# A two-mixer decoder layer: q|k and y transposed by DMA, and a step reordered around two PSUM banks

### What does this kernel compute?

```python
def hybrid_layer(x, c, positions, w_ada, b_ada, g_pre, w_in, gmlp_ln_g, gmlp_ws, gmlp_bs, ret_gn_g, w_out, g_post):
    mod = jnp.einsum('bd,de->be', jax.nn.silu(c), w_ada) + b_ada
    shift, scale, gate = jnp.split(mod, 3, axis=-1)
    h = rmsnorm(x, g_pre) * (1.0 + scale[:, None, :]) + shift[:, None, :]
    proj = jnp.einsum('bsd,de->bse', h, w_in)                    # 1024 -> 7 x 512
    gu, gv, gg, rq, rk, rv, rg = jnp.split(proj, PROJ_SPLITS, axis=-1)
    y_gmlp = gmlp_branch(gu, gv, gg, gmlp_ln_g, gmlp_ws, gmlp_bs)
    y_ret = retention_branch(rq, rk, rv, rg, positions, ret_gn_g)
    y = jnp.concatenate([y_gmlp, y_ret], axis=-1)
    y = rmsnorm(jnp.einsum('bsm,md->bsd', y, w_out), g_post)     # z = y @ w_out
    return x + gate[:, None, :] * y
# gmlp_branch, per 128-position chunk: gu * (tril(ws) @ LayerNorm(gv) + b) * silu(gg)
# retention_branch, 4 heads of 128, per chunk: rotary q, k; scores = (q k^T) * decay mask;
#   o = scores v + q state; state = decay * state + k^T v; GroupNorm(o) * silu(rg)
```

### What was edited?

From step 3 on, the transposes of the rotated q|k and of y are DMA transposes that SyncE issues (SBUF to SBUF); TensorE's eight blocks and ScalarE's copy remain only for the first two chunks and the last one of q|k and for the last one of y. TensorE's step goes gate v, scores, kv, v, o, then q|k; before it went q|k's transpose, gate v, q|k, scores, kv, v, o. On VectorE the mask and z's product of the step before come ahead of gate v's sums, the state follows them, and the rotary products come behind the sums of o. On GpSimd the residual sum of the step before moves to directly behind `lnr`, and `rs` ahead of `gnr`. Z's squares are summed in two halves, each when its bank is finished. The out store of a chunk is issued one step later.

```diff
+            def qk_transpose(g):
+                e.wait_ge(s_["pool_rot"], g + 1)
+                e.wait_ge(s_["pe_o"], g)
+                e.dma_start_transpose(out=qkT[:].rearrange("p (k t) -> p k t", k=8), in_=qk[g % 2][:]).then_inc(d_["qkT"], 16)
+
+            def y_transpose(c):
+                e.wait_ge(s_["dve_yg"], c + 1)
+                e.wait_ge(s_["pool_yr"], c + 1)
+                if c >= 3:
+                    e.wait_ge(s_["pe_z"], 2 * (c - 2))
+                e.dma_start_transpose(out=yT[c % 3][:].rearrange("p (k t) -> p k t", k=8), in_=y[c % 2][:]).then_inc(d_[f"yT{c % 3}"], 16)
...
-            for s in range(2, G + LO):
-                if s >= N0 and s + 5 < G:
+            for s in range(N0, G + LO + 1):
+                if s + 5 < G:
                     front(s + 5)
+                c = s - LO - 1
+                if c >= 0:
+                    if c < G - LO:
+                        e.wait_ge(s_["pool_res"], c + 1)
+                    else:
+                        e.wait_ge(s_["dve_res"], c - (G - LO) + 1)
+                    e.dma_start(out=out_d[c * 128:(c + 1) * 128, :], in_=xb[c % 3][:]).then_inc(d_[f"o{c % 3}"], 16)
                 if s - 2 < G:
                     c = s - 2
                     if c >= 3:
                         e.wait_ge(d_[f"o{c % 3}"], 16 * (c // 3))
                     load(xb[c % 3][:], x_d[c * 128:(c + 1) * 128, :], f"xb{c % 3}")
...
+                if s < G - 1:
+                    qk_transpose(s)
+                if s - 1 < G - 1:
+                    y_transpose(s - 1)
...
         # GpSimd's step
-            for s in range(N0, G + LO):
+            for s in range(N0, G + LO + 1):
                 g, c = s - 1, s - LO
                 if s < G:
                     lnr_(s)
+                if 0 <= c - 1 < G - LO:
+                    res(c - 1)
+                if g < G and has_state(g):
+                    state(g)
+                if s < G:
                     ln(s)
+                if s + 3 < G:
+                    rs(s + 3)
                 if g < G:
-                    if has_state(g):
-                        state(g)
                     gnr_(g)
                 if s < G:
                     rot(s)
                 if g < G:
                     yr(g)
-                if s + 3 < G:
-                    rs(s + 3)
                 if 0 <= c < G:
                     zr_(c)
-                    if c < G - LO:
-                        res(c)
...
         # TensorE's step
-                qk_transpose(g)
...
                 project(b_gv(s), s, O_GV, "pe_gv")
...
+                scores(g)
+                if has_state(g):
+                    e.wait_ge(s_["dve_hT"], s + 1)
+                    kv(g)
...
+                project(b_v(s), s, O_RV, "pe_v")
+                e.wait_ge(s_["act_on"], g)
...
+                o_(g)
...
                 qk_(s)
-                scores(g)
-                if has_state(g):
-                    e.wait_ge(s_["act_yT"], s - 1)
-                    kv(g)
...
-                project(b_v(s), s, O_RV, "pe_v")
-                e.wait_ge(s_["act_on"], g)
...
-                o_(g)
...
-                y_transpose(s - 1)
...
         # VectorE's step
+                if s > N0 and s < G:
+                    ug_yg(s - 1)
+                if g < G:
+                    mask(g)
+                if c >= 1:
+                    zt(c - 1)
...
+                if s < G:
+                    gv_stats(s)
+                if g < G and has_state(g):
+                    state(g)
+                if s < G:
+                    vp_(s)
+                    lnb_(s)
+                if s + 3 < G:
+                    rt(s + 3)
+                if g < G:
+                    o_stats(g)
+                if s < G:
+                    rot_cos(s)
+                    rot_sin(s)
...
+                if g < G:
+                    gnb_(g)
+                if s + 1 < G:
+                    hT_half(s + 1)
...
-                if s > N0 and s < G:
-                    ug_yg(s - 1)
-                if s < G:
-                    gv_stats(s)
...
-                    lnb_(s)
...
-                if g < G:
-                    mask(g)
-                    if has_state(g):
-                        state(g)
-                if s < G:
-                    rot_cos(s)
...
-                if g < G:
-                    o_stats(g)
-                if s < G:
-                    rot_sin(s)
-                    vp_(s)
-                if g < G:
-                    gnb_(g)
-                if s + 1 < G:
-                    hT_half(s + 1)
-                if s + 3 < G:
-                    rt(s + 3)
...
-                if c >= 0:
+                if 0 <= c < G:
                     z_mean(c)
-                    zt(c)
```

More of the change, by code:

```diff
@@ L37 @@
 DMA_SEMS = (
-    "c0 c1 c2 wa0 wa1 wa2 wa3 wq0 wq1 wq2 wq3 wq4 wq5 wq6 wq7 w_gv w_rv w_rg w_gg w_gu w_o wo gate s4 "
-    "x0 x1 x2 xb0 xb1 xb2 o0 o1 o2"
+    "c0 c1 c2 wa0 wa1 wa2 wa3 wq0 wq1 wq2 wq3 wq4 wq5 wq6 wq7 w_gv w_rv w_rg w_gg w_gu w_o wo0 wo1 gate s4 "
+    "qkT yT0 yT1 yT2 x0 x1 x2 xb0 xb1 xb2 o0 o1 o2"
 ).split()
@@ L92, in build_program @@
         lngB, gCt = sb("lngB", [128, 512]), sb("gCt", [128, 512])
-        wo_stage = sb("wo_stage", [128, D])
+        wo_stage0 = sb("wo_stage", [128, D])
         wsTb = sb("wsTb", [128, 512], BF16)
@@ L116, in build_program @@
         gnb = [sb(f"gnb{i}", [128, 4]) for i in range(2)]
-        zss = [sb(f"zss{i}", [128, 1]) for i in range(2)]
+        zss = [sb(f"zss{i}", [128, 2]) for i in range(2)]
         zra = [sb(f"zra{i}", [128, 1]) for i in range(2)]
@@ L127, in build_program @@
         wsTf = ug
+        wo_stage = (wo_stage0, tmpz)
         wq_stage = [t[:] for t in (At, Bt, xb[0], xb[1], xb[2], tmpz, gp[0], gp[1])]
@@ L147, in build_program @@
         b_mix = lambda c: (p6, p3, p6)[c] if c < N0 else p6
-        b_yT = lambda c: p5 if c == 0 else p4
         b_z = lambda c: pr[:] if c in (G - 4, G - 2) else pq[:]
@@ L160, in has_state, with wait_qkT, wait_yT @@
             return g % NCH != NCH - 1
+        def wait_qkT(e, g):
+            if g < 2:
+                e.wait_ge(s_["act_qkT"], g + 1)
+            elif g == G - 1:
+                e.wait_ge(s_["act_qkT"], 3)
+            else:
+                e.wait_ge(d_["qkT"], 16 * (g - 1))
+        def wait_yT(e, c):
+            if c == G - 1:
+                e.wait_ge(s_["act_yT"], 1)
+            else:
+                e.wait_ge(d_[f"yT{c % 3}"], 16 * (c // 3 + 1))
         h4 = lambda ap: ap.rearrange("p (h d) -> p h d", h=4)
@@ L197, in _ @@
             for k in range(4):
-                if k > 0:
-                    e.wait_ge(s_["act_wo"], k)
-                load(wo_stage[:], wout_d[(4 + k) * 128:(5 + k) * 128, :], "wo")
-            for s in range(2, G + LO):
-                if s >= N0 and s + 5 < G:
-                    front(s + 5)
+                if k == 2:
+                    qk_transpose(2)
+                if k >= 2:
+                    e.wait_ge(s_["act_wo"], k - 1)
+                load(wo_stage[k % 2][:], wout_d[(4 + k) * 128:(5 + k) * 128, :], f"wo{k % 2}")
+            load(xb[0][:], x_d[0:128, :], "xb0")
+            y_transpose(0)
+            y_transpose(1)
+            for s in range(N0, G + LO + 1):
+                if s + 5 < G:
+                    front(s + 5)
+                c = s - LO - 1
+                if c >= 0:
+                    if c < G - LO:
+                        e.wait_ge(s_["pool_res"], c + 1)
+                    else:
+                        e.wait_ge(s_["dve_res"], c - (G - LO) + 1)
+                    e.dma_start(out=out_d[c * 128:(c + 1) * 128, :], in_=xb[c % 3][:]).then_inc(d_[f"o{c % 3}"], 16)
                 if s - 2 < G:
@@ L208, in _ @@
                     load(xb[c % 3][:], x_d[c * 128:(c + 1) * 128, :], f"xb{c % 3}")
-                if 0 <= s - LO < G:
-                    c = s - LO
-                    if c < G - LO:
[L212 to L215, removed]
+                if s < G - 1:
+                    qk_transpose(s)
+                if s - 1 < G - 1:
+                    y_transpose(s - 1)
             for b in range(3):
@@ L272, in yr @@
                 if g >= 2:
-                    e.wait_ge(s_["pe_yT"], g - 1)
+                    wait_yT(e, g - 2)
                 e.wait_ge(s_["act_rg"], g + 1)
@@ L369, in scores @@
             def scores(g):
-                e.wait_ge(s_["act_qkT"], g + 1)
+                wait_qkT(e, g)
                 for h in range(4):
@@ L408, in y_transpose @@
                 for k in range(8):
-                    ins = e.transpose(b_yT(c).bitcast(BF16)[:, k * 128:(k + 1) * 128], y[c % 2][:, k * 128:(k + 1) * 128], identb[:])
+                    ins = e.transpose(p4.bitcast(BF16)[:, k * 128:(k + 1) * 128], y[c % 2][:, k * 128:(k + 1) * 128], identb[:])
                 ins.then_inc(s_["pe_yT"], 1)
             def out(c):
-                e.wait_ge(s_["act_yT"], c + 1)
+                wait_yT(e, c)
```

(147 more changed lines are left out.)

### What does the profiler show before the change?

The page is one execution under the profiler, slowest core; times in us unless marked ns, Lnnn a source line. Parts: engine busy times, 40 slices in busy tenths (PEclk is TensorE's granted clock), DMA queues, the critical chain, the costliest instruction groups (busy, mean ns, idle before and its releaser), DMA issues.

```text
span 698.7 us, 13775 instructions; the slowest of 8 cores (693.5 to 698.7 us)
## 1 busy us (share of the span) xinstructions
PE 622.5 (89%) x3930; PEld 314.5 (45%) x3930; DVE 445.6 (64%) x1271; ACT 369.7 (53%) x724; POOL 378.8 (54%) x344
## 2 busy tenths in 40 slices
PE   0179878899898999899998999899989999899984
PEld 0123334455454555455554455455445555455431
DVE  1035636766866666766686766766676667777635
ACT  1133256556365666656656566656665665554342
POOL 2145541456454666566665666566666665665630
PEclk9999999899999999999999999999999999999988
DMA  8999996312222122122222222222212221111113
GB/s 139 200 327 189 181 173 130 122 61 91 91 92 77 64 81 82 63 91 91 91 91 91 92 91 91 86 87 80 75 40 92 91 92 61 61 61 62 61 61 151
DMA packets 24369, 70.84 MB, mean 101 GB/s; under 512 B 2152, under 2 KB 7656, under 8 KB 24296
## 3 DMA queue, kind: packets, MB, share of 16 engines
q1 hardware_dynamic: 16280, 57.38, 24.2%
q0 software_dynamic: 8016, 12.58, 12.3%
HBM read 65.76 MB, written 16.78 MB: 118 GB/s over the span
## 4 chain that ended last, share of the span: by engine, by line
DVE 31%; PE 28%; issue 17%; ACT 9%; POOL 6%; DMA 6%; DVEq 1%; ACTq 1%; POOLq 0%; SPq 0%
PE pr L355 7%; DMA stage<-w_ada 5%; PE pq L355 5%; PE pq L416 5%; PE p L355 4%; DVE Bt L880 3%; ACT junk L700 3%; POOL lnr L243 3%; DVE y L865 3%; ACT onb L678 3%; DVE gnst L825 3%; DVE lnst L825 3%; PE pq L423 2%; DVE gnb L850 2%; POOL zr L279 2%
## 5 line engine op out<-in xcount | busy, mean ns | idle before, releaser
L355 PE MATMUL pr<-w_in_sb,hT 128*128 128x512 bf16 x760 | 176.4, 382 | 0.5 <-ACT vh L669 0.5
L355 PE MATMUL pq<-w_in_sb,hT 128*128 128x512 bf16 x512 | 119.2, 386 | 12.2 <-DVE tmpz L924 12.2
L355 PE MATMUL p<-w_in_sb,hT 128*128 128x512 bf16 x520 | 123.8, 382 | 0.0
L416 PE MATMUL pq<-w_out_sb,yT 128*128 128x512 bf16 x480 | 108.4, 379 | 1.9 <-DVE tmpz L924 1.1
L355 PEld LDWEIGHTS pr<-w_in_sb,hT 128*128 128x128 bf16 x760 | 72.2, 98 | 78.2 <-issue 4.2
L284 POOL TENSOR_TENSOR xb<-xb,tmpz 128x1024 f32<-128x1024 f32 x28 | 66.2, 2365 | 47.1 <-DVE tmpz L924 47.1
L678 ACT ACTIVATE onb<-p,gnb,gnr 128x128 bf16<-128x128 f32 x128 | 48.2, 457 | 76.3 <-DVE gnb L850 76.3
L355 PEld LDWEIGHTS pq<-w_in_sb,hT 128*128 128x128 bf16 x512 | 50.4, 100 | 77.1 <-issue 21.1
L669 ACT ACTIVATE vh<-pr,lnb,lnr 128x128 f32<-128x128 f32 x120 | 45.2, 458 | 72.2 <-DVE lnb L840 72.2
L249 POOL TENSOR_TENSOR vln<-vh,lngB 128x512 bf16<-128x512 f32 x32 | 40.6, 1269 | 69.6 <-ACT vh L669 66.0
L416 PEld LDWEIGHTS pq<-w_out_sb,yT 128*128 128x128 bf16 x480 | 45.3, 97 | 63.6 <-issue 12.9
(11 more groups left out here) (131 smaller groups left out, 1009.3 us busy)
## 6 DMA issues: line engine op xcount, KB each, us to landing
xf<-x SPq DMA_DIRECT2D x32, 512.0 KB, 4.7
xb<-x SPq DMA_DIRECT2D x32, 512.0 KB, 3.9
out<-xb SPq DMA_DIRECT2D x32, 512.0 KB, 2.9
w_in_sb<-w_in POOLq DMA_DIRECT2D x10, 512.0 KB, 28.5
stage<-w_ada POOLq DMA_DIRECT2D x8, 512.0 KB, 13.5
stage<-w_ada POOLq DMA_DIRECT2D x2, 1024.0 KB, 48.9
wo_stage<-w_out SPq DMA_DIRECT2D x4, 512.0 KB, 6.5
xb<-w_in SPq DMA_DIRECT2D x3, 512.0 KB, 11.7
```

The lines of the kernel that those rows point to most:

```text
L355: ins = e.matmul(ps, lhsT=hT[c % 3][:, k, :], rhs=w_in[:, k, col0:col0 + 512], start=(k == 0), stop=(k == 7))
L416: ins = e.matmul(b_z(c)[:, half * 512:(half + 1) * 512], lhsT=yT[c % 3][:, k * 128:(k + 1) * 128], rhs=w_out[:, k, half * 512:(half + 1) * ...
```

### How fast was the old version?

| | |
|---|---|
| time, median of 3 runs | 698.52 us (698.04 to 701.66) |
| the profiled execution, its own time | 700.91 us |
| its span, slowest of 8 cores | 698.7 us (the others from 693.5) |
| busy share: PE, DVE, ACT, POOL | 89%, 64%, 53%, 54% |
| granted TensorE clock, 300 to 600 us | 1.00 |
| mean of one: mask (L894), z's product (L924) on DVE | 0.692, 1.284 us |
| mean of one: gate v's sums, bn_stats (L825), bn_aggr (L829), four each | 0.284, 0.157 us |
| PE waiting for z's product before q/k, 150 to 620 us | 12.2 us in 6 waits, 2.3 us at most |
| ACT copies qkT (L655), yT (L661), mean of one | 1.022, 1.019 us |

### What happened to the run time?

New time over old: 1.077, so slower.

| | before | after |
|---|---|---|
| time, median | 698.28 us | 752.90 us |
| ratio | | 1.077 (95% interval 1.073 to 1.081) |
| profiled execution, its own time | 700.91 us | 751.81 us |
| span, slowest core | 698.7 us | 750.2 us |
| busy PE | 89% | 81% |

The change makes the kernel 7.7% slower. Of the 51.5 us between the two spans, 4.5 us are lost before the first z product, 19 x 1.84 = 35 us in the 19 steps behind it, and 12 us in the rest: 14.4 us in the eight steps that follow, less 2.4 us at the end.

A forecast was written before the change was run, and what follows sets the result against it. The prediction took a ring from scores through VectorE, GpSimd and the DMA transpose to the next scores as the new limit, 17.3 us a step. From 698.5 us it took 11 us over 28 steps and 5 us of waits: 683 us, range 662 to 726.

The forecast's parts named there:

- TensorE sets the pace: In the main loop before the change, TensorE was taken as the limit, busy nearly throughout, at 17.70 us a step.
- two transposes less: On TensorE, removing the y and q|k transposes saves about 0.9 us a step, down to 16.8 us.
- The DMA transpose lands 2.9 us after its issue: SyncE's 256 KB transpose was given the 2.9 us latency of a 512 KB store; break-even latency 3.3 us.
- the ring: Loop from scores through VectorE's and GpSimd's work and the DMA transpose to the next scores; new limit, 17.3 us a step.
- The strongest counter-case: DMA transpose takes 4.5 us from rotary sum to scores: 18.9 us a step, about 730 us; chances called close.
- no other path grows longer: In the changed main loop, only the ring was counted as the new limit, at 17.3 us a step.
- The waits for z's product: TensorE's waits in every fourth step, 12.2 us in all; 5 us counted as saved because q|k comes 2 us later.

### Why was the prediction wrong?

The main cause of the measured outcome (752.9 us in place of 698.3): the change put GpSimd's residual sum (128x1024, 2.35 us) directly behind `lnr` (1/std of gate v), the result for which VectorE waits before it forms `lnb` (128x4, minus mean times 1/std of gate v). `lnb` reads two tensors in SBUF and did not run while GpSimd's instruction ran. It took 2.2 us in place of 0.16 in nearly every step; ScalarE's normalisation of gate v waited for it, and TensorE waited 2.7 us a step for that, with part of the matmuls behind the wait at 1.2 GHz. With `lnb` alone rewritten to read one tensor and a per-partition scalar, the changed kernel took 699.4 us in place of 752.9. With the residual sum alone cut into two instructions it took 711.7 us.

- *TensorE sets the pace, so two transposes less are worth 0.9 us a step: right in the amount, wrong in the pace.* With the DMA transposes alone, in the old orders, a step took 19.12 us against 19.09. The old step was taken for 17.70 us, from a row that a window had cut; it was 18.13 us between steps without the extra wait for z's product. And a path beside TensorE was as long. These are VectorE's product of z (`tmpz`), its second rotary product (`Bt`) and its next product of z, before and then with the DMA transposes alone:

```profile
405.48 1.29 DVE L924 SCALAR_TENSOR_TENSOR tmpz<-pq,zr,gp 128x1024 f32<-128x1024 f32 x1 [0.88 <-POOL zr L279]
...
416.03 1.21 DVE L880 TENSOR_TENSOR Bt<-pq,sinT 128x1024 f32<-128x1024 f32 x1
...
423.61 1.28 DVE L924 SCALAR_TENSOR_TENSOR tmpz<-pq,zr,gp 128x1024 f32<-128x1024 f32 x1 [0.88 <-POOL zr L279]
```

```profile
413.53 1.28 DVE L944 SCALAR_TENSOR_TENSOR tmpz<-pq,zr,gp 128x1024 f32<-128x1024 f32 x1 [0.88 <-POOL zr L314]
...
424.08 1.21 DVE L900 TENSOR_TENSOR Bt<-pq,sinT 128x1024 f32<-128x1024 f32 x1
...
431.67 1.28 DVE L944 SCALAR_TENSOR_TENSOR tmpz<-pq,zr,gp 128x1024 f32<-128x1024 f32 x1 [0.88 <-POOL zr L314]
```

  That is 18.13 and 18.14 us. On this path VectorE, GpSimd and ScalarE wait for each other, and in these steps no wait along it is for TensorE: ScalarE, for one, waits 2.3 to 2.4 us for VectorE's `gnb` and from there runs without a pause to the squares of z, which the next z's product needs. The work taken off TensorE thus became waiting: q|k may not be written into z's banks before z's product is done, and TensorE waited for it in every step, 25.0 us in all in place of 12.2. This is read from the two traces; no run shortened that path alone.
- *The DMA transpose lands 2.9 us after its issue, and its ring decides: the size was right (3.1 us), the ring was not the limit.* The strongest counter-case was a transpose of 4.5 us, and 730 us. It named the right side with the wrong cause, and at 730 us it lay outside the stated range (662 to 726). In the loop TensorE waited for no transpose, and the time came back without a change to any of them. The Trainium skill, "VectorE: DVE Perf Modes", section "The three transpose paths", gives 1309 ns for a DMA transpose of 128x128 bf16; no run here has that size, and one of eight such blocks took 3.1 us to land.
- *The ring is 4.4 us on VectorE, 10 us on GpSimd and the transpose's latency, 17.3 us in all, and no other path grows longer: the length was right, and that no other path grows longer is the step that failed.* In the changed kernel the scores, `lnr` and the end of the second rotary sum lie so:

```profile
434.44 0.39 PE L412 MATMUL pr<-qkT 128*128 128x128 bf16 x4
...
438.61 1.02 POOL L281 TENSOR_TENSOR lnr<-lnr,neghalf 128x4 f32<-128x4 f32 x1 [5.83 <-DVE lnr L866]
...
447.78 1.28 POOL L296 TENSOR_TENSOR qk<-At,Bt 128x512 bf16<-128x512 f32 x1
```

  That is 4.2 us and 10.4 us (to 449.06); with 3.1 us for the transpose the ring is 17.7 us, in steps of 20.0 us and more. The longer path is not in the sum: from `lnr` over VectorE's `lnb` and ScalarE's normalisation of gate v to TensorE's next projection, which writes the same bank. The prediction put `lnb` and any wait behind it at nothing; `lnb` took 2.23 us, and TensorE waited 2.7 us a step. The change had moved an instruction on GpSimd to where VectorE would next need SBUF with two operands, and the time that `lnb` had taken in its old place did not hold in the new one. The trace of before showed it: `gnb` (the same product for the output of the retention) has the same form and size as `lnb`, and took 0.98 us where `lnb` took 0.16, because a rotary sum on GpSimd was running. In one timeline of the kernel before:

```profile
399.23 1.27 POOL L257 TENSOR_TENSOR qk<-At,Bt 128x512 bf16<-128x512 f32 x1 [0.18 <-DVE Bt L880]
399.54 0.98 DVE L850 SCALAR_TENSOR_TENSOR gnb<-gnmv,gnr 128x4 f32<-128x4 f32 x1
...
411.57 0.16 DVE L840 SCALAR_TENSOR_TENSOR lnb<-lnmv,lnr 128x4 f32<-128x4 f32 x1 [1.27 <-POOL lnr L243]
```

  `gnb` ends at 400.52, the rotary sum at 400.50. `lnb` had an idle GpSimd beside it. The Trainium skill, "SBUF — State Buffer", section "SBUF: two separate sides", has the rule: a VectorE instruction with two SBUF inputs and a GpSimd instruction that reads SBUF share a pair of ports, and whichever starts first holds it to its end. This case agrees, three times over: with 1.27 us of GpSimd ahead of it `lnb` took 1.15 us, with half a residual sum (half of 2.48 us) 1.14, with a whole one (2.35 us) 2.23.
- *The waits for z's product, 12.2 us, would fall by 5 us: better than that.* They fell to 1.8 us. It was not enough.
- *What was not in the sum at all.* First, the order on VectorE: z's product now stands behind the mask, and the mask behind the scores, so gate v's sums (`lnst`) start 4.1 us behind the start of gate v's projection, where they started 3.0 us behind it. With `lnb` freed, TensorE still waited 1.07 us a step for gate v's normalisation, about what the two transposes give. The first two lines are from before, the other two from the kernel with `lnb` freed:

```profile
405.65 1.89 PE L355 MATMUL pr<-w_in_sb,hT 128*128 128x512 bf16 x8
...
408.66 0.88 DVE L825 BATCH_NORM_STATS2 lnst<-pr 128x6 f32<-128x128 f32 x4
```

```profile
408.10 1.89 PE L394 MATMUL pr<-w_in_sb,hT 128*128 128x512 bf16 x8
...
412.21 0.88 DVE L855 BATCH_NORM_STATS2 lnst<-pr 128x6 f32<-128x128 f32 x4
```

  That the rest of the wait is due to this order is argued from these lines; a run with the sums first was not made. Second, the start: y's first DMA transposes are issued behind the last loads of the weights, VectorE waited 9.8 us for the first one, and the loop's first z product came 4.5 us later than before (7.2 us with the transposes alone).

What remains of the change once `lnb` is freed is 0.3% faster than before (699.4 us against 701.9; 0.2 to 0.4%): 0.2 us a step (18.86 against 19.09), less the loss at the start.

### What carries over to other kernels?

Before moving a GpSimd instruction, look at which VectorE instruction will start while it runs: if that one reads two tensors in SBUF, as `lnb` did here, it can last as long as the rest of GpSimd's instruction, however few numbers it has. Cut the long GpSimd instruction, or let the short one read a tensor and a per-partition scalar; both helped here. Putting the long one elsewhere was not tried. Work taken off a busy engine is worth something only as far as the next limit lies below: an engine that is busy nearly throughout need not set the pace. Change that one thing alone, and see whether the step becomes shorter.

### What did the runs show of the hardware that had not been expected?

- Behind a wait of 2.6 to 2.9 us TensorE's clock fell in some steps (granted 0.67 in one stretch of 5.2 us, the 16 matmuls 5.30 us) and in others not (3.61 us); a mean of 0.67 is part 2.4 GHz and part 1.2 GHz. With the residual sum cut in two it fell behind the two waits of 2.00 us (5.30 us) and not behind those of 1.56 to 1.75 us. Behind waits of about 1 us, with `lnb` rewritten, no such group was seen.
- Four `tensor_scalar` of 128x1 had a mean of 0.206 us each, but ran in 0.58 us together, inside a GpSimd instruction that held up a single two-tensor instruction of 128x4 to its end.
- A DMA transpose of 128x1024 bf16 from SBUF to SBUF keeps SyncE's queue 1.22 us for its issue. While weights were still being loaded the two first transposes of y took 8.3 us of the queue:

```profile
114.01 8.30 SPq L202 DMA_TRANSPOSE yT<-y  x2
```
